# Layer ends of a two-layer hybrid trunk: row sums loaded and finished in pairs of tiles, and the next layer's first weights held until the sums have landed

**Profile.** The page is one execution under the profiler, slowest core; times in us unless marked ns, Lnnn a source line. Parts: engine busy times, 40 slices in busy tenths (PEclk is TensorE's granted clock), DMA queues, the critical chain, the costliest instruction groups (busy, mean ns, idle before and its releaser), DMA issues.

```text
span 3323.1 us, 33572 instructions
## 1 busy us (share of the span) xinstructions
PE 2769.5 (83%) x11755; PEld 1708.0 (51%) x11755; DVE 1985.1 (60%) x2471; ACT 1282.5 (39%) x1839; POOL 418.2 (13%) x461
## 2 busy tenths in 40 slices
PE   5999989667965999999997499897794877777873
PEld 3556755454754777777775247564564322222221
DVE  1899264887546899999995398847854111111111
ACT  3010121624554788788775401225353111111111
POOL 0111001442013200000000000005310000000000
PEclk7999999879977999999998699998896999999996
DMA  5555311002555999999998223110055999999995
GB/s 221 193 198 192 114 38 51 13 0 81 209 201 209 373 370 382 383 379 373 380 382 289 112 66 102 38 51 13 13 197 225 356 401 399 403 402 404 402 404 208
DMA packets 212270, 766.78 MB, mean 231 GB/s; under 512 B 18286, under 2 KB 60334, under 8 KB 212174
## 3 DMA queue, kind: packets, MB, share of 16 engines
q1 hardware_dynamic: 191822, 691.93, 54.4%
q0 software_dynamic: 18784, 68.30, 6.5%
q10 hardware_dynamic: 1568, 5.28, 0.4%
HBM read 727.66 MB, written 37.78 MB: 230 GB/s over the span
## 4 chain that ended last, share of the span: by engine, by line
PE 61%; DVE 13%; DMA 11%; SPq 8%; ACT 4%; issue 2%; POOL 0%; DVEq 0%; ACTq 0%; POOLq 0%
PE PS L930 22%; PE PS L704 16%; SPq L609 7%; DMA wraw<-in_exp_w_gate 6%; PE PS L889 5%; PE PS L716 4%; PE PS L977 3%; PE PS L634 2%; DVE cacc L1554 2%; DMA wraw<-in_exp_w_down 2%; PE PS L873 1%; DVE GB L1636 1%; DVE acc L1524 1%; DMA yt<-y_d 1%; PE PS L781 1%
## 5 line engine op out<-in xcount | busy, mean ns | idle before, releaser
L704 PE MATMUL PS<-uT,wslot 128*128 128x512 f32 (+1 forms) x1792 | 624.0, 508 | 6.9 <-ACT uT L1170 6.3
L1764 DVE TENSOR_TENSOR wlo<-wr,whi 128x1408 fp32r<-128x1408 f32 (+1 forms) x427 | 593.9, 1454 | 53.4 <-ACT whi L1339 53.3
L1339 ACT CAST whi<-wr 128x1408 fp32r<-128x1408 f32 (+1 forms) x432 | 507.8, 1241 | 43.8 <-PE PS L930 38.9
L704 PEld LDWEIGHTS PS<-uT,wslot 128*128 128x128 f32 x1792 | 342.9, 193 | 267.2 <-issue 230.9
L1554 DVE SCALAR_TENSOR_TENSOR cacc<-vT,par,cacc 128x783 f32<-128x783 f32 (+1 forms) x464 | 429.7, 926 | 16.5
L977 PE MATMUL PS<-wraw,selF 128*64 128x512 f32 (+1 forms) x1536 | 335.3, 577 | 107.4 <-DMA wraw<-in_exp_w_up 64.0
L977 PEld LDWEIGHTS PS<-wraw,selF 128*64 128x64 f32 x1536 | 104.6, 139 | 329.5 <-issue 183.1
L1838 DVE TENSOR_TENSOR gB<-PS,gB 64x1408 f32<-64x1408 f32 x16 | 25.9, 1617 | 369.5 <-ACT gB L1410 369.5
L930 PE MATMUL PS<-whi,shi 128*96 128x512 f32 (+1 forms) x768 | 206.8, 378 | 11.9 <-DVE slo L1780 11.9
L2071 POOL TENSOR_TENSOR eps<-masks 128x1 f32<-128x1 f32 x64 | 38.3, 598 | 1365.3 <-DVE idg L1758 981.9
L977 PE MATMUL PS<-wraw,hT 128*64 128x512 f32 x704 | 182.9, 608 | 31.8 <-DMA wraw<-in_exp_w_down 27.4
(11 more groups left out here) (279 smaller groups left out, 3845.7 us busy)
## 6 DMA issues: line engine op xcount, KB each, us to landing
wr<-in_exp_w_gate SPq DMA_DIRECT2D x128, 704.0 KB, 7.3
wr<-in_exp_w_up SPq DMA_DIRECT2D x128, 704.0 KB, 7.2
wr<-in_exp_w_down SPq DMA_DIRECT2D x176, 512.0 KB, 5.5
wraw<-in_exp_w_gate SPq DMA_DIRECT2D x64, 1408.0 KB, 23.0
wraw<-in_exp_w_up SPq DMA_DIRECT2D x64, 1408.0 KB, 25.0
wraw<-in_exp_w_down SPq DMA_DIRECT2D x80, 1024.0 KB, 21.0
aslot<-in_ada_w SPq DMA_DIRECT2D x43, 1024.0 KB, 6.7
wslot<-in_w_in SPq DMA_DIRECT2D x40, 1024.0 KB, 7.9
```

Of the source, the lines that this page charges most:

```text
L704: m = pe.matmul(seg_banks(u, s), wv[:, k, (i % 2) * P:(i % 2 + 1) * P], uT[:, k, SEG[s][0]:SEG[s][0] + SEG[s][1]], start=k == 0, stop=k == ...
L1339: act.copy(whi[:, slot, 0:width], wr[:, slot, 0:width]).then_inc(S("hi_made"), 1)
L1764: TT(wlo[:, slot, 0:width], wr[:, slot, 0:width], whi[:, slot, 0:width].bitcast(F32), ALU.subtract).then_inc(S("lo_made"), 1)
```

**Old kernel.**

| what | value |
|---|---|
| median of three runs | 3323.65 us (3323.05 to 3326.55) |
| the profiled execution's own time | 3324.88 us |
| its span (first to last instruction) | 3323.1 us |
| PE busy | 83% of the span |
| DVE busy | 60% |
| ACT busy | 39% |
| POOL busy | 13% |
| HBM traffic | 230 GB/s over the span |

**Task.**

```python
def rms_norm(x, g):
    xf = x.astype(jnp.float32)
    y = xf * lax.rsqrt(jnp.mean(xf * xf, axis=-1, keepdims=True) + EPS)
    return (y * g.astype(jnp.float32)).astype(x.dtype)
...
    for i in range(DEPTH):
...
        u_lat = rms_norm(x, mix_pre_g[i]) * (1.0 + sc1) + sh1
        u_ctx = rms_norm(ctx, mix_pre_g[i]) * (1.0 + csc1) + csh1
...
        x = x + g2 * rms_norm(expert_choice_ffn(u, router_w[i], exp_w_gate[i], exp_w_up[i], exp_w_down[i]), moe_post_g[i])
        if not last:
...
            ctx = ctx + cg2 * rms_norm(expert_choice_ffn(uc, router_w[i], exp_w_gate[i], exp_w_up[i], exp_w_down[i]), moe_post_g[i])
```

**Modification.** At the end of each layer, the sums yt and the residual rows xr are loaded by one transfer for each pair of tiles, each with a semaphore of its own, in the order xr of the first pair, (wait for the last addition), yt of all pairs, xr of the other pairs. ACT squares a pair and takes its root as soon as that pair has landed; DVE finishes the pairs one after the other. The next layer's norm is done by pairs as well, and stands at the end of layer 0 in ACT's and DVE's lists, woven into it. SP, at the start of layer 1, waits for all of yt before it issues the first weights. The norm of the input rows at the start of layer 0 takes its roots and reciprocals by pairs too. The counts of the semaphores (the hunks ahead of line 531) are changed to match.

```diff
--- before.py
+++ after.py
...
@@ -530,6 +531,9 @@
                     q = t % STEPS_A
                     return ada_w[la].rearrange("(k p) n -> p k n", p=P)[:, 2 * q:2 * q + 2, si * D:(si + 1) * D]
 
+                if L:
+                    for p in range(len(pairs(LAYERS[L - 1][1]))):
+                        sp.wait_ge(*counter(L - 1)(f"yt_in{p}", 16))
                 n = 0
                 for kind, i in order:
                     if kind == "ada" and i == WS:
@@ -1124,20 +1128,17 @@
                                    bias=par[:, COL["conv_b"] + j:COL["conv_b"] + j + 1]).then_inc(S("conv_done"), 1)
 
 
-                rows_in = xt if L == 0 else xr
                 if L == 0:
                     act.wait_ge(sem("x_in"), 16 * NT)
-                for t in range(NT):
-                    if L:
-                        act.wait_ge(*counter(L - 1)("xf_ready", t + 1))
-                    after(act.activation(junk[:], rows_in[:, t, :], ACT.Square, accum_out=ss[:, t:t + 1]))
-                if L == 0:
+                    for t in range(NT):
+                        after(act.activation(junk[:], xt[:, t, :], ACT.Square, accum_out=ss[:, t:t + 1]))
                     take_rows(0)
-                act.activation(ss[:, 8:8 + NT], ss[:, 0:NT], ACT.Sqrt, bias=eps[:, 0:1], scale=1.0 / D).then_inc(
-                    S("x_rms"), 1)
-                act.wait_ge(*W("x_rstd", 1))
-                for t in range(NT):
-                    act.mul(xt[:, t, :], rows_in[:, t, :], rstd[:, t:t + 1]).then_inc(S("xn_ready"), 1)
+                    for p in range(NT // 2):
+                        act.activation(ss[:, 8 + 2 * p:10 + 2 * p], ss[:, 2 * p:2 * p + 2], ACT.Sqrt, bias=eps[:, 0:1],
+                                       scale=1.0 / D).then_inc(S("x_rms"), 1)
+                    act.wait_ge(*W("x_rstd", NT // 2))
+                    for t in range(NT):
+                        act.mul(xt[:, t, :], xt[:, t, :], rstd[:, t:t + 1]).then_inc(S("xn_ready"), 1)
                 n = -1
                 for kind, i in order:
                     if kind == "ada":
@@ -1447,11 +1448,38 @@
                 if L < DEPTH - 1:
                     modulation_job(L + 1, 0)
 
-                act.wait_ge(*W("yt_in", 16))
-                for n, t in enumerate(main):
-                    after(act.activation(junk[:], yt[:, t, :], ACT.Square, accum_out=ss[:, t:t + 1]))
-                act.activation(ss[:, 8:8 + NT], ss[:, 0:NT], ACT.Sqrt, bias=eps[:, 0:1], scale=1.0 / D).then_inc(
-                    S("f_rms"), 1)
+                def sum_rms(p):
+
+                    act.wait_ge(*W(f"yt_in{p}", 16))
+                    pair = pairs(main)[p]
+                    for t in pair:
+                        after(act.activation(junk[:], yt[:, t, :], ACT.Square, accum_out=ss[:, t:t + 1]))
+                    act.activation(ss[:, 8 + pair[0]:10 + pair[0]], ss[:, pair[0]:pair[0] + 2], ACT.Sqrt, bias=eps[:, 0:1],
+                                   scale=1.0 / D).then_inc(S("f_rms"), 1)
+
+                def next_rms(p):
+
+                    for t in pairs(main)[p]:
+                        act.wait_ge(*W("xf_ready", t + 1))
+                        after(act.activation(junk[:], xr[:, t, :], ACT.Square, accum_out=ss[:, t:t + 1]))
+                    act.activation(ss[:, 8 + 2 * p:10 + 2 * p], ss[:, 2 * p:2 * p + 2], ACT.Sqrt, bias=eps[:, 0:1],
+                                   scale=1.0 / D).then_inc(S("x_rms"), 1)
+
+                def next_rows_scaled(p):
+
+                    act.wait_ge(*counter(L + 1)("x_rstd", p + 1))
+                    for t in pairs(main)[p]:
+                        act.mul(xt[:, t, :], xr[:, t, :], rstd[:, t:t + 1]).then_inc(S("xn_ready"), 1)
+
+                for p in range(len(pairs(main))):
+                    sum_rms(p)
+                if L < DEPTH - 1:
+                    next_rms(0)
+                    next_rms(1)
+                    next_rows_scaled(0)
+                    next_rms(2)
+                    next_rows_scaled(1)
+                    next_rows_scaled(2)
 
 
         @block.vector
@@ -1481,8 +1509,13 @@
                 def inv(dst, src):
                     return dve.reciprocal(dst, src)
 
-                dve.wait_ge(*W("x_rms", 1))
-                inv(rstd[:, 0:NT], ss[:, 8:8 + NT]).then_inc(S("x_rstd"), 1)
+                def next_rstd(L_, p):
+
+                    dve.wait_ge(*counter(L_)("x_rms", p + 1))
+                    inv(rstd[:, 2 * p:2 * p + 2], ss[:, 8 + 2 * p:10 + 2 * p]).then_inc(S("x_rstd"), 1)
+
+                for p in range(NT // 2) if L == 0 else ():
+                    next_rstd(L, p)
                 dtr = lambda i: dts[:, i, :].rearrange("p (t h) -> p t h", t=NT)
                 over_t = lambda i: hdrow[:, i, :].unsqueeze(1).to_broadcast([P, NT, 2 * H])
 
@@ -1881,14 +1914,26 @@
                         low(dn(NE - 1, j), D)
                     scatter_rows(1, NE - 1)
 
-                dve.wait_ge(*W("f_rms", 1))
-                chain(inv(rstd[:, 0:NT], ss[:, 8:8 + NT]))
-                dve.wait_ge(*W("gpb2_in", 32))
-                dve.wait_ge(*W("xr_in", 16))
-                for n, t in enumerate(main):
-                    st = 0 if t >= NCT else 1
-                    chain(STT(yt[:, t, :], yt[:, t, :], rstd[:, t:t + 1], gpb2[:, st, :], ALU.mult, ALU.mult))
-                    TT(xr[:, t, :], xr[:, t, :], yt[:, t, :], ALU.add).then_inc(S("xf_ready"), 1)
+                def finish_rows(p):
+
+                    pair = pairs(main)[p]
+                    f = pair[0]
+                    dve.wait_ge(*W("f_rms", p + 1))
+                    chain(inv(rstd[:, f:f + 2], ss[:, 8 + f:10 + f]))
+                    if p == 0:
+                        dve.wait_ge(*W("gpb2_in", 32))
+                    dve.wait_ge(*W(f"xr_in{p}", 16))
+                    for t in pair:
+                        st = 0 if t >= NCT else 1
+                        chain(STT(yt[:, t, :], yt[:, t, :], rstd[:, t:t + 1], gpb2[:, st, :], ALU.mult, ALU.mult))
+                        TT(xr[:, t, :], xr[:, t, :], yt[:, t, :], ALU.add).then_inc(S("xf_ready"), 1)
+
+                for p in range(len(pairs(main))):
+                    finish_rows(p)
+                    if p and L < DEPTH - 1:
+                        next_rstd(L + 1, p - 1)
+                if L < DEPTH - 1:
+                    next_rstd(L + 1, NT // 2 - 1)
 
 
         @block.gpsimd
@@ -2096,16 +2141,20 @@
                 for e in range(NE - 4, NE):
                     scatter(e % 2, e, NE + e)
 
-                rows = lambda d: d.rearrange("(t p) n -> p t n", p=P)[:, main[0]:NT, :]
                 if L:
                     pool.wait_ge(*W("pair_used", PAIRS * NE))
                 else:
                     pool.wait_ge(*W("unit_used", UNITS * NE))
                 for st in range(2):
                     pool.dma_start(gpb2[:, st, :], gp_d[L, 1, st, :].partition_broadcast(P)).then_inc(S("gpb2_in"), 16)
-                pool.dma_start(xr[:, main[0]:NT, :], rows(x1_d)).then_inc(S("xr_in"), 16)
+                part = lambda d, p: d[pairs(main)[p][0] * P:(pairs(main)[p][0] + 2) * P, :].rearrange("(t p) n -> p t n", p=P)
+                into = lambda b, p: b[:, pairs(main)[p][0]:pairs(main)[p][0] + 2, :]
+                pool.dma_start(into(xr, 0), part(x1_d, 0)).then_inc(S("xr_in0"), 16)
                 pool.wait_ge(*W("scattered", 32 + 16 * NE))
-                pool.dma_start(yt[:, main[0]:NT, :], rows(y_d)).then_inc(S("yt_in"), 16)
+                for p in range(len(pairs(main))):
+                    pool.dma_start(into(yt, p), part(y_d, p)).then_inc(S(f"yt_in{p}"), 16)
+                for p in range(1, len(pairs(main))):
+                    pool.dma_start(into(xr, p), part(x1_d, p)).then_inc(S(f"xr_in{p}"), 16)
                 for n in range(len(main)):
                     store_out(pool, L, main, n)
             pool.wait_ge(*counter(DEPTH - 1)("out_stored", 16 * len(main)))
```

More of the change, by code:

```diff
@@ L443, in count @@
         TOTAL.update({name: total for name in names.split()})
-    count(1, "f_rms x_rms x_rstd pads_ready sp_abs sp_exp sp_one sp_ln a_exp da_ready wdt_ready var_taken "
+    count(1, "pads_ready sp_abs sp_exp sp_one sp_ln a_exp da_ready wdt_ready var_taken "
              "affT_done affT_taken gi_ready giT_done")
+    count(NT // 2, "f_rms x_rms x_rstd")
     count(NT, "yT_fa yT_fd yhi_dve norm_dve")
@@ L463, in build @@
     count(2 * 16, "gpb_in gpb2_in")
-    count(16, "rw_in xr_in yt_in")
+    count(16, "rw_in xr_in0 xr_in1 xr_in2 yt_in0 yt_in1 yt_in2")
     count(16 * NT // 2, "sz_out0 sz_out1 szl_in0 szl_in1 x1_out0 x1_out1 xn_out0 xn_out1 "
```

**Estimate beforehand.** Bound taken: serial chains of waits behind the sums' landing at the layer boundary and end. −21.1 − 7.2 + 0.65 = −27.65 us on 3324.88 gives 3297.2, less 1.23 for the median: 3296.0 us, range 3291 to 3304.

**Outcome.** Faster: a run takes 1.0% less time than it did.

The changed kernel runs in 3289.4 us (median of four runs, 3288.2 to 3300.0) against 3324.3 for the kernel before (four runs); the ratio is 0.990, interval 0.9887 to 0.9914. That is 34.9 us less.

The account below looks back on a forecast made before the run.

Parts of the forecast that it names:

- The boundary: Between layer 0 and layer 1: the first projection starts at 1861.5 instead of 1882.6 us, a gain of 21.1 us.
- The price of the landing: First yt pair at the boundary, priced from the kernel's end, where POOL's queue runs alone: lands at 1827.5 us.
- the other price: Same landing, taking 12.8 us of weights and xr at 405 GB/s off today's: 1824.4 us, kept for the range.
- the chain behind it: ACT and DVE work from the first yt pair's landing at 1827.5 to the first projection at 1861.5 us.
- The end: Kernel's end: by order alone the last addition on DVE ends at 3305.8 instead of 3312.96 us, gain 7.2 us.
- The start: Norm at the start of layer 0: two more roots of 0.33 us on ACT ahead of the scaling, cost 0.65 us.
- Cover of the weights: Weights released at 1832.5 us: first two slots land by 1848 or so, cost nothing, some 13 us of cover.
- Pieces: Rival on POOL's loads: each piece after the first pays 1.6 us in turn, time 3299 us; chance 0.07.
- Onward: Layer 1 behind its first projection: nothing waits for a transfer begun earlier, so it moves as a whole.
- landing together: Rival: one queue's transfers advance side by side, first yt pairs land 10 and 5 us later, time 3311; chance 0.08.
- giving back: Rival: something in layer 1 has its own time, the boundary's 21 us vanish, about 3317 us; chance 0.04.
- late weights: Rival: TensorE waits for weights at the first projection, slower if they land beyond 1889 us; chance 0.03.

Follow-up runs that it names:

- e2_hold_only: The kernel before with only SP's wait for yt added ahead of the first weights; median 3317.26 us, ratio 0.9982.
- f_before_a: The kernel before, unaltered, run for a second trace; span 3319.4 us.
- e0_again: The changed kernel run once more, unaltered; median 3289.98 us, span of its trace 3288.1 us.
- f_after: The changed kernel, unaltered, run for a third trace; span 3290.2 us, its one run 32.9 us below the kernel before.
- f_halves: The changed kernel with every pair's load cut into one transfer for each tile; median 3293.74 us.

**Why the prediction was right or wrong.**

**The boundary** (21.1 forecast): 21.2 in the first pair of traces, 21.4 between the means of three (70.8 and 49.4). The landing was forecast 16.3 us after A and came at 15.3 to 16.5, the pairs 2.5 us apart and came 2.6 apart, the first projection 50.3 after A and came at 48.9 to 50.2. Single pairs of traces give 19.8 to 22.5, so the agreement to a tenth is luck, that to a microsecond or so is not. It came from the places forecast: the landing gives 14.6 (30.4 to 15.8), the chain behind it 6.7 (40.4 to 33.6, forecast 34.0). The price of the landing was right to take from the kernel's end, as the slow start is there; the other price would have been 2 to 3 us early. Parts undone one by one in the changed kernel: SP's wait 2.9, the late xr 4.6, the weaving 2.0. They do not add up to the whole, as they depend on each other (the wait alone takes 5.1 off the kernel before), and no run has the pairs alone.

**The end** (7.2): 7.7 in the first traces, 7.4 between the means; alone, 6.9 by the stretch and 7.6 by the medians. **The start** (cost 0.65): the three roots take 0.67 us where the one took 0.30, and the scaling begins at 44.0 instead of 43.7, so about 0.35; half as dear as taken, and too little to matter. **Cover of the weights**: they were released at 1835.7, the second slot landed at 1836.2 + 15.5 = 1851.7, 12.5 us ahead of the first projection (13 forecast), and TensorE waited for none of them. **Pieces**: the fixed cost that the Trainium skill gives a transfer of GpSimd's (DMA: Bandwidth & Descriptors, "Anatomy of one DMA") is not paid in turn here: the pairs land 2.6 us apart, and their bytes alone need 1.05 MB / 0.405 = 2.6. DVE waited for no xr.

**Onward** is the step that was mis-sized: "nothing there waits for a transfer begun earlier, so it moves as a whole", taken as 0. Layer 1 moved as a whole as far as transfers go, but its length isn't a constant. B to C lies between 1383.6 and 1394.5 us in the fourteen traces, and nearly all of the spread arises ahead of the first expert's gather: B to there takes 682.5 to 692.9, from there to C 701.1 to 704.0. It is shorter, by and large, where the scan's granted clock is higher (1383.6 to 1387.6 at 0.92 and 0.93, 1391.9 to 1394.5 at 0.83 and 0.84, anything between 1389.3 and 1393.6 at 0.88 and 0.89).

Between the means of three traces B to C is 2.0 shorter in the changed kernel, with 1.4 lost ahead of A. In most runs of the changed kernel it must be more: eight of its nine times lie from 3288.2 to 3292.0, where 3324 − 28.8 (21.4 and 7.4) would be 3295. So a further 4 to 6 us came with the change, and that is why the median lies below the range; the prediction has no term for it, and its cause stays open. The clock at the start of the projections is one candidate: in their first 8 us it is 0.79 or more in eight of the nine traces with the new boundary, and 0.64 to 0.67 in three of the five with the old one. But the other two are e2_hold_only, 0.79, and f_before_a, 1.00, so the new order of transposes isn't needed for it. What is open shouldn't be counted as the change's own work.

The rivals: landing together is excluded by the pairs' landings, giving back by the spans, late weights by TensorE's waits.

**What to carry to other kernels.**

Where one queue feeds a serial chain, order it by first use and cut it so that the chain can start on the first piece; bytes wanted later, on this queue or another, go behind, if the row that will want them says that there is cover. Price such a move from a stretch of the same trace in which the queue runs alone. And split a result by stretches before crediting it: compare several traces of unaltered stages, since a stage of short matmuls can take several microseconds more or less from one execution to the next, here 1387.5 to 1394.5 us in three traces of one kernel.

**What was not expected.**

Besides the scan: the first gather of layer 1's experts comes sooner behind the instruction ahead of it on POOL. The kernel before, then e0_again:

```profile
2572.29 1.00 POOL L2076 DMA_INDIRECT sel<-xn_d,idg  x1 [1.21 <-issue]
```

```profile
2545.30 0.99 POOL L2121 DMA_INDIRECT sel<-xn_d,idg  x1 [0.50 <-POOL eps L2116]
```

0.7 us of idle time that waits for nothing the profile shows is gone (1.22 in f_before_a, 0.50 in f_after), on the chain, though neither instruction was edited. It goes with the new boundary, not with the execution: 1.21 or 1.22 in the five traces with the old one, 0.50 in the nine with the new one, where POOL's list has four more transfers ahead of this gather (ten more in f_halves). About 0.4 of it is still there some 35 us later, a small part of what layer 1 gained. Whether the four transfers, issued some 700 us earlier, are the cause was not tried.
